# Spare products of 512 columns on TensorE in the weights' stage of a chunk-causal encoder layer

**Profile.** One profiled execution on the slowest core, in us unless ns is written; L12 is line 12 of the kernel. 1 busy time (PEld: TensorE's weight loads), 2 busy tenths in 40 slices (PEclk: granted clock), 3 DMA queues, 4 the chain that ended last, 5 costly groups with the idle time before them and its releaser, 6 DMA issues.

```text
span 914.8 us, 33977 instructions; the slowest of 8 cores (905.8 to 914.8 us)
## 1 busy us (share of the span) xinstructions
PE 870.7 (95%) x12992; PEld 621.2 (68%) x12992; DVE 653.8 (71%) x1265; ACT 588.4 (64%) x1175; POOL 246.2 (27%) x435
## 2 busy tenths in 40 slices
PE   5898999998999989999989999999999999999993
PEld 3687657676777667677667667776777776667751
DVE  3587877675877766877658877777776878678763
ACT  5676676656666766666636776667666576676653
POOL 1000242331322433113433222222222132231245
PEclk8999999999999999999999999999999999999998
DMA  9999977666958998777879676675777757697653
GB/s 275 320 323 285 228 131 137 126 118 110 141 116 131 138 114 155 120 133 142 115 122 154 125 127 139 130 123 119 120 115 122 125 92 125 140 175 134 116 103 106
DMA packets 271152, 134.22 MB, mean 147 GB/s; under 512 B 249360, under 2 KB 257808, under 8 KB 267792
## 3 DMA queue, kind: packets, MB, share of 16 engines
q1 hardware_dynamic: 261632, 125.69, 69.3%
q0 software_dynamic: 9360, 6.36, 6.5%
HBM read 57.22 MB, written 19.94 MB: 84 GB/s over the span
## 4 chain that ended last, share of the span: by engine, by line
PE 82%; DMA 9%; DVE 3%; issue 2%; ACT 1%; POOL 1%; SPq 0%; DVEq 0%; ACTq 0%; POOLq 0%
PE bk L440 34%; PE bk L536 11%; PE bk L435 11%; PE bk L523 6%; PE bk L526 6%; PE scores L475 4%; PE pv L503 4%; PE bk L546 3%; DMA late<-late 3%; PE scores L483 2%; DMA Wg<-wa 2%; DMA yaT<-yb 1%; DMA VC<-wa 1%; DMA xsT<-xsb 1%; DVE nm L840 1%
## 5 line engine op out<-in xcount | busy, mean ns | idle before, releaser
L440 PE MATMUL bk<-xsT,Win 128*128 128x128 bf16 x6336 | 383.0, 220 | 5.7 <-DMA xsT<-xsb 3.0
L440 PEld LDWEIGHTS bk<-xsT,Win 128*128 128x128 bf16 x6336 | 362.1, 98 | 17.8 <-issue 6.4
L660 ACT ACTIVATE Pe<-scores,nm 128x640 bf16<-128x640 f32 (+4 forms) x264 | 199.5, 759 | 111.0 <-DVE nm L840 107.3
L840 DVE TENSOR_REDUCE nm<-scores 128x1 f32<-128x640 f32 (+4 forms) x264 | 198.3, 776 | 49.4 <-PE scores L483 47.3
L536 PE MATMUL bk<-Wg,late 128*128 128x512 bf16 x528 | 124.1, 379 | 4.8 <-DMA late<-late 4.5
L435 PE MATMUL bk<-Win,xsT 128*128 128x512 bf16 x528 | 125.3, 382 | 1.4 <-DVE Win L736 1.4
L988 POOL TENSOR_TENSOR xr<-xr,gt 128x512 f32<-128x512 f32 x66 | 86.5, 1314 | 89.2 <-DVE gt L884 77.1
L951 POOL TENSOR_TENSOR st<-st,cst 128x1 f32<-128x1 f32 x99 | 20.2, 204 | 275.7 <-ACT late L666 123.9
L536 PEld LDWEIGHTS bk<-Wg,late 128*128 128x128 bf16 x528 | 48.9, 98 | 57.9 <-issue 7.0
L435 PEld LDWEIGHTS bk<-Win,xsT 128*128 128x128 bf16 x528 | 48.8, 98 | 52.8 <-issue 3.1
L884 DVE SCALAR_TENSOR_TENSOR gt<-gt,bk 128x512 f32<-128x512 f32 x66 | 44.8, 683 | 49.7 <-ACT gt L677 44.0
(11 more groups left out here) (123 smaller groups left out, 1093.4 us busy)
## 6 DMA issues: line engine op xcount, KB each, us to landing
xr<-xa SPq DMA_DIRECT2D x33, 512.0 KB, 4.6
ya<-xr SPq DMA_DIRECT2D x33, 512.0 KB, 3.2
Wg<-wa SPq DMA_DIRECT2D x8, 1024.0 KB, 10.5
Wout<-wa SPq DMA_DIRECT2D x6, 1024.0 KB, 8.9
...
```

The costliest lines, as they stand in the source:

```text
L440: i = T_.matmul(bank[:, 128 * j:128 * j + 128], lhsT=Win[:, d, f:f + 128], rhs=X[:, d, :], start=(d == 0), stop=(d == 7), skip_group_check ...
L660: S_.activation(out=Pe[:, j % 2, lo // 128:5, e, :], in_=scores_ps[:, e, lo:640].rearrange("p (b k) -> p b k", k=128), func=AF.Exp, bias=n ...
L840: V_.tensor_reduce(out=nm[:, n % 2, h:h + 1], in_=scores_ps[:, e, keys_from(n):640], axis=mybir.AxisListType.X, op=ALU.max, negate=True).t ...
```

**Old kernel.**

| | before |
|---|---|
| median of 3 runs | 917.74 us (913.92 to 921.95) |
| the profiled execution | 915.89 us |
| its span, slowest core (all cores) | 914.8 us (905.8 to 914.8) |
| TensorE, busy share of the span | 870.7 us, 95% |
| VectorE | 653.8 us, 71% |
| ScalarE | 588.4 us, 64% |
| chain that ended last, TensorE's share | 82% |
| chain that ended last, DMA's share | 9% |

**Task.**

```python
def prompt_layer(x, p, norm_in, w_in, conv_w, rel_bias, norm_conv, norm_att, w_out,
                 ple_norm, w_ple_gate, w_ple_proj):
    xn = rmsnorm(x, norm_in)
    h, bg, cg, zc, q, k, v, za = project_in(xn, w_in)        # 1024 -> 8 x 512
    u = cg * h
    u_ext = jnp.pad(u, ((0, 0), (CONV_W - 1, 0), (0, 0)))
    yc = bg * short_conv(u_ext, conv_w, S) * jax.nn.silu(zc)
    ...
    ya = band_attention(qc, k_band, v_band, rel, valid, rel_bias).reshape(B, S, D_ATT)
    ya = ya * jax.nn.silu(za)                                # own chunk of 64 and 8 before it
    x = x + merge_out(yc, ya, norm_conv, norm_att, w_out)
    x = per_layer_embed(x, p, ple_norm, w_ple_gate, w_ple_proj)
    return x, k_state, v_state, conv_state
```

**Change tried.** Six units `D_k.count` are put into TensorE's list, all ahead of the projection `Pv_0`. Each waits for turn k's bank as the unit of that turn will, and then writes `count` products of 128x512 into it, on zeros for k = 0 and on the q weights otherwise. The unit of that turn begins the bank anew later. Turn 0 is `Pq_0`, turn 2 `Pk_0`, turn 5 `Pv_0`. The rest of the list is as before, as are the other engines' programs.

```diff
 PE_ORDER = order("""
-    X_0 X_1 X_2 Pq_0 Pq_1 X_3 Pk_0 Pk_1 S_0 Pk_2 S_0.1 Pv_0 S_0.2 Pv_1 ...
+    X_0 D_0.20 X_1 D_0.3 X_2 D_0.3 Pq_0 Pq_1 X_3 D_2.5 Pk_0 Pk_1 S_0 Pk_2 D_5.5 S_0.1 D_5.5 Pv_0 S_0.2 Pv_1 ...
...
+            def spare(k, count):
+
+                wait_turn(TURNS[k])
+                bank = bank_of(TURNS[k])
+                for _ in range(count):
+                    if k == 0:
+                        T_.matmul(bank[:], lhsT=Pe[:, 0, 0, 0, :], rhs=Pe[:, 0, 0:2].rearrange("p b e k -> p (b e k)"), start=True, stop=True, skip_group_check=True)
+                    else:
+                        T_.matmul(bank[:], lhsT=Win[:, 0, COL["q"]:COL["q"] + 128], rhs=Win[:, 0, COL["q"]:COL["q"] + 512], start=True, stop=True, skip_group_check=True)
+
...
                 if what == "X":
                     transpose_x(n)
+                elif what == "D":
+                    spare(n, j)
```

More of the change, by code:

```diff
@@ L97 @@
 PE_ORDER = order("""
-    X_0 X_1 X_2 Pq_0 Pq_1 X_3 Pk_0 Pk_1 S_0 Pk_2 S_0.1 Pv_0 S_0.2 Pv_1 Ph_0 Ph_1 V_0 S_0.3 Ph_2 V_0.1 Pc_0 Ph_3 S_1 Pc_1 Pc_2 Pa_0 V_0.2 V_0.3 Pa_1 S_1.1 Pk_3 Pc_3 Pq_2 Pb_0 Pa_2 S_1.2 Pb_1 V_1
-    Pz_0 S_1.3 V_1.1 Pz_1 Pv_2 st_0 S_2 Pq_3 Ph_4 st_1 V_1.2 S_2.1 V_1.3 Pq_4 Pb_2 wo_0 S_2.2 Pa_3 wo_0.1 V_2 Pz_2 S_2.3 V_2.1 Pb_3 S_3 Pc_4 V_2.2 wo_1 st_2 Pv_3 V_2.3 wo_1.1 S_3.1 Pz_3 g_0 g_0.1
-    p_0 p_0.1 V_3 S_3.2 Pk_4 wo_2 S_3.3 V_3.1 wo_2.1 Pb_4 V_3.2 g_1 p_1 g_1.1 p_1.1 st_3 S_4 Pv_4 Pa_4 g_2 V_3.3 g_2.1 p_2 S_4.1 Pz_4 Pk_5 V_4 S_4.2 Ph_5 Pc_5 p_2.1 Pv_5 Pa_5 V_4.1 S_4.3 Pq_5 wo_3
@@ L101 @@
-    wo_3.1 st_4 V_4.2 S_5 Pb_5 Pz_5 Pq_6 V_4.3 Ph_6 Pv_6 S_5.1 g_3 p_3 V_5 g_3.1 p_3.1 Pk_6 S_5.2 wo_4 wo_4.1 S_5.3 V_5.1 Pc_6 Pb_6 S_6 Pq_7 Pk_7 V_5.2 Ph_7 st_5 V_5.3 g_4 p_4 g_4.1 p_4.1 S_6.1
-    Pc_7 Pb_7 Pa_6 Pa_7 S_6.2 V_6 V_6.1 wo_5 Pz_6 S_6.3 wo_5.1 Pv_7 S_7 Pz_7 V_6.2 st_6 Pq_8 V_6.3 Pk_8 S_7.1 Ph_8 g_5 p_5 g_5.1 p_5.1 S_7.2 wo_6 wo_6.1 S_7.3 V_7 V_7.1 st_7 Pc_8 Pa_8 S_8 Pb_8
-    Pv_8 V_7.2 V_7.3 Pz_8 Pq_9 Pk_9 S_8.1 g_6 Ph_9 S_8.2 V_8 p_6 g_6.1 p_6.1 S_8.3 wo_7 wo_7.1 S_9 V_8.1 st_8 Pc_9 Pa_9 Pb_9 Pv_9 V_8.2 V_8.3 Pz_9 Pq_10 g_7 S_9.1 p_7 Pk_10 g_7.1 p_7.1 S_9.2 V_9
@@ L104 @@
-    Ph_10 wo_8 S_9.3 wo_8.1 V_9.1 st_9 Pc_10 Pa_10 S_10 Pb_10 Pv_10 V_9.2 V_9.3 Pz_10 Pq_11 g_8 S_10.1 p_8 Pk_11 g_8.1 p_8.1 S_10.2 V_10 Ph_11 wo_9 S_10.3 wo_9.1 V_10.1 st_10 Pc_11 Pa_11 S_11
-    Pb_11 Pv_11 V_10.2 V_10.3 Pz_11 Pq_12 g_9 S_11.1 p_9 Pk_12 g_9.1 p_9.1 S_11.2 V_11 Ph_12 wo_10 S_11.3 wo_10.1 V_11.1 st_11 Pc_12 Pa_12 S_12 Pb_12 Pv_12 V_11.2 V_11.3 Pz_12 Pq_13 g_10 S_12.1
-    p_10 g_10.1 Pk_13 p_10.1 Ph_13 S_12.2 V_12 Pc_13 wo_11 S_12.3 V_12.1 wo_11.1 Pv_13 S_13 Pk_14 V_12.2 Pa_13 Pb_13 V_12.3 st_12 S_13.1 Pz_13 g_11 Pq_14 p_11 g_11.1 S_13.2 V_13 p_11.1 Pv_14 wo_12
@@ L107 @@
-    S_13.3 V_13.1 wo_12.1 st_13 V_13.2 Ph_14 S_14 Pc_14 Pa_14 S_14.1 Pb_14 V_13.3 Pq_15 Pz_14 Pk_15 V_14 g_12 S_14.2 p_12 g_12.1 wo_13 S_14.3 p_12.1 wo_13.1 Ph_15 V_14.1 S_15 V_14.2 st_14 Pv_15
-    Pc_15 S_15.1 Pa_15 V_14.3 Pk_16 S_15.2 Pb_15 Pq_16 V_15 S_15.3 g_13 V_15.1 Pz_15 g_13.1 S_16 wo_14 wo_14.1 st_15 Ph_16 p_13 V_15.2 p_13.1 Pv_16 S_16.1 V_15.3 Pc_16 Pa_16 Pq_17 g_14 V_16 g_14.1
-    p_14 wo_15 S_16.2 wo_15.1 Pb_16 V_16.1 Pz_16 Ph_17 Pc_17 p_14.1 Pa_17 S_16.3 Pk_17 Pb_17 Pv_17 Pz_17 S_17 g_15 V_16.2 st_16 V_16.3 p_15 g_15.1 S_17.1 Ph_18 p_15.1 Pk_18 Pq_18 S_17.2 V_17 wo_16
@@ L110 @@
-    st_17 Pc_18 wo_16.1 S_17.3 V_17.1 Pv_18 Pa_18 S_18 V_17.2 Pb_18 Pz_18 V_17.3 Pq_19 g_16 S_18.1 p_16 g_16.1 Pk_19 p_16.1 S_18.2 Ph_19 wo_17 S_18.3 V_18 wo_17.1 V_18.1 st_18 Pc_19 Pa_19 S_19
-    Pb_19 Pv_19 V_18.2 V_18.3 Pz_19 Pq_20 g_17 S_19.1 p_17 Pk_20 g_17.1 p_17.1 S_19.2 V_19 Ph_20 wo_18 S_19.3 wo_18.1 V_19.1 st_19 Pc_20 Pa_20 S_20 Pb_20 Pv_20 V_19.2 V_19.3 Pz_20 Pq_21 g_18
-    S_20.1 p_18 Pk_21 g_18.1 p_18.1 S_20.2 V_20 Ph_21 wo_19 S_20.3 wo_19.1 V_20.1 st_20 Pc_21 Pa_21 S_21 Pb_21 Pv_21 V_20.2 V_20.3 Pz_21 Pq_22 g_19 S_21.1 p_19 Pk_22 g_19.1 p_19.1 S_21.2 V_21
@@ L113 @@
-    Ph_22 wo_20 S_21.3 wo_20.1 V_21.1 st_21 Pc_22 Pa_22 S_22 Pb_22 Pv_22 V_21.2 V_21.3 Pz_22 Pq_23 g_20 S_22.1 p_20 Pk_23 g_20.1 p_20.1 S_22.2 V_22 Ph_23 wo_21 S_22.3 wo_21.1 V_22.1 st_22 Pc_23
-    Pa_23 S_23 Pb_23 Pv_23 V_22.2 V_22.3 Pz_23 Pq_24 g_21 S_23.1 p_21 Pk_24 g_21.1 p_21.1 S_23.2 V_23 Ph_24 wo_22 S_23.3 wo_22.1 V_23.1 st_23 Pc_24 Pa_24 S_24 Pb_24 Pv_24 V_23.2 V_23.3 Pz_24 Pq_25
-    g_22 S_24.1 p_22 Pk_25 g_22.1 p_22.1 S_24.2 V_24 Ph_25 wo_23 S_24.3 wo_23.1 V_24.1 st_24 Pc_25 Pa_25 S_25 Pb_25 Pv_25 V_24.2 V_24.3 Pz_25 Pq_26 g_23 S_25.1 p_23 Pk_26 g_23.1 V_25 S_25.2 st_25
@@ L116 @@
-    p_23.1 Ph_26 Pc_26 S_25.3 wo_24 V_25.1 wo_24.1 S_26 Pv_26 V_25.2 Ph_27 V_25.3 S_26.1 Pc_27 Pa_26 Pk_27 Pb_26 S_26.2 Pz_26 Pv_27 V_26 S_26.3 V_26.1 Pq_27 g_24 g_24.1 S_27 st_26 V_26.2 wo_25
-    p_24 wo_25.1 S_27.1 p_24.1 Pa_27 V_26.3 Ph_28 Pk_28 S_27.2 V_27 Pc_28 Pb_27 V_27.1 Pz_27 S_27.3 Pq_28 g_25 g_25.1 p_25 S_28 p_25.1 wo_26 V_27.2 Pv_28 Pa_28 wo_26.1 V_27.3 S_28.1 st_27 Pb_28
-    Pz_28 S_28.2 Ph_29 Pq_29 S_28.3 Pc_29 g_26 Pk_29 g_26.1 V_28 wo_27 V_28.1 S_29 p_26 p_26.1 wo_27.1 st_28 V_28.2 Pb_29 S_29.1 Pa_29 V_28.3 Pv_29 Ph_30 S_29.2 Pk_30 Pq_30 V_29 S_29.3 g_27 p_27
@@ L119 @@
-    Pz_29 g_27.1 V_29.1 p_27.1 V_29.2 S_30 Pv_30 Pc_30 st_29 S_30.1 V_29.3 wo_28 Pa_30 S_30.2 wo_28.1 V_30 Pk_31 S_30.3 Pb_30 Pq_31 Pz_30 V_30.1 V_30.2 Ph_31 S_31 Pc_31 g_28 p_28 wo_29 S_31.1
-    g_28.1 V_30.3 Pv_31 wo_29.1 S_31.2 p_28.1 V_31 Ph_32 Pa_31 Pc_32 st_30 S_31.3 Pk_32 V_31.1 Pq_32 Pb_31 S_32 Pz_31 V_31.2 Pb_32 S_32.1 V_31.3 st_31 Pv_32 wo_30 S_32.2 wo_30.1 g_29 S_32.3 V_32
-    p_29 V_32.1 Pa_32 Pz_32 g_29.1 p_29.1 V_32.2 V_32.3 wo_31 st_32 wo_31.1 g_30 p_30 g_30.1 p_30.1 wo_32 wo_32.1 g_31 g_31.1 p_31 p_31.1 g_32 p_32 g_32.1 p_32.1
+    X_0 D_0.20 X_1 D_0.3 X_2 D_0.3 Pq_0 Pq_1 X_3 D_2.5 Pk_0 Pk_1 S_0 Pk_2 D_5.5 S_0.1 D_5.5 Pv_0 S_0.2 Pv_1 Ph_0 Ph_1 V_0 S_0.3 Ph_2 V_0.1 Pc_0 Ph_3 S_1 Pc_1 Pc_2 Pa_0 V_0.2 V_0.3 Pa_1 S_1.1 Pk_3
@@ new lines @@
+    Pc_3 Pq_2 Pb_0 Pa_2 S_1.2 Pb_1 V_1 Pz_0 S_1.3 V_1.1 Pz_1 Pv_2 st_0 S_2 Pq_3 Ph_4 st_1 V_1.2 S_2.1 V_1.3 Pq_4 Pb_2 wo_0 S_2.2 Pa_3 wo_0.1 V_2 Pz_2 S_2.3 V_2.1 Pb_3 S_3 Pc_4 V_2.2 wo_1 st_2 Pv_3
+    V_2.3 wo_1.1 S_3.1 Pz_3 g_0 g_0.1 p_0 p_0.1 V_3 S_3.2 Pk_4 wo_2 S_3.3 V_3.1 wo_2.1 Pb_4 V_3.2 g_1 p_1 g_1.1 p_1.1 st_3 S_4 Pv_4 Pa_4 g_2 V_3.3 g_2.1 p_2 S_4.1 Pz_4 Pk_5 V_4 S_4.2 Ph_5 Pc_5
+    p_2.1 Pv_5 Pa_5 V_4.1 S_4.3 Pq_5 wo_3 wo_3.1 st_4 V_4.2 S_5 Pb_5 Pz_5 Pq_6 V_4.3 Ph_6 Pv_6 S_5.1 g_3 p_3 V_5 g_3.1 p_3.1 Pk_6 S_5.2 wo_4 wo_4.1 S_5.3 V_5.1 Pc_6 Pb_6 S_6 Pq_7 Pk_7 V_5.2 Ph_7
@@ new lines @@
+    st_5 V_5.3 g_4 p_4 g_4.1 p_4.1 S_6.1 Pc_7 Pb_7 Pa_6 Pa_7 S_6.2 V_6 V_6.1 wo_5 Pz_6 S_6.3 wo_5.1 Pv_7 S_7 Pz_7 V_6.2 st_6 Pq_8 V_6.3 Pk_8 S_7.1 Ph_8 g_5 p_5 g_5.1 p_5.1 S_7.2 wo_6 wo_6.1 S_7.3
+    V_7 V_7.1 st_7 Pc_8 Pa_8 S_8 Pb_8 Pv_8 V_7.2 V_7.3 Pz_8 Pq_9 Pk_9 S_8.1 g_6 Ph_9 S_8.2 V_8 p_6 g_6.1 p_6.1 S_8.3 wo_7 wo_7.1 S_9 V_8.1 st_8 Pc_9 Pa_9 Pb_9 Pv_9 V_8.2 V_8.3 Pz_9 Pq_10 g_7 S_9.1
+    p_7 Pk_10 g_7.1 p_7.1 S_9.2 V_9 Ph_10 wo_8 S_9.3 wo_8.1 V_9.1 st_9 Pc_10 Pa_10 S_10 Pb_10 Pv_10 V_9.2 V_9.3 Pz_10 Pq_11 g_8 S_10.1 p_8 Pk_11 g_8.1 p_8.1 S_10.2 V_10 Ph_11 wo_9 S_10.3 wo_9.1
@@ new lines @@
+    V_10.1 st_10 Pc_11 Pa_11 S_11 Pb_11 Pv_11 V_10.2 V_10.3 Pz_11 Pq_12 g_9 S_11.1 p_9 Pk_12 g_9.1 p_9.1 S_11.2 V_11 Ph_12 wo_10 S_11.3 wo_10.1 V_11.1 st_11 Pc_12 Pa_12 S_12 Pb_12 Pv_12 V_11.2
+    V_11.3 Pz_12 Pq_13 g_10 S_12.1 p_10 g_10.1 Pk_13 p_10.1 Ph_13 S_12.2 V_12 Pc_13 wo_11 S_12.3 V_12.1 wo_11.1 Pv_13 S_13 Pk_14 V_12.2 Pa_13 Pb_13 V_12.3 st_12 S_13.1 Pz_13 g_11 Pq_14 p_11 g_11.1
+    S_13.2 V_13 p_11.1 Pv_14 wo_12 S_13.3 V_13.1 wo_12.1 st_13 V_13.2 Ph_14 S_14 Pc_14 Pa_14 S_14.1 Pb_14 V_13.3 Pq_15 Pz_14 Pk_15 V_14 g_12 S_14.2 p_12 g_12.1 wo_13 S_14.3 p_12.1 wo_13.1 Ph_15
@@ new lines @@
+    V_14.1 S_15 V_14.2 st_14 Pv_15 Pc_15 S_15.1 Pa_15 V_14.3 Pk_16 S_15.2 Pb_15 Pq_16 V_15 S_15.3 g_13 V_15.1 Pz_15 g_13.1 S_16 wo_14 wo_14.1 st_15 Ph_16 p_13 V_15.2 p_13.1 Pv_16 S_16.1 V_15.3
+    Pc_16 Pa_16 Pq_17 g_14 V_16 g_14.1 p_14 wo_15 S_16.2 wo_15.1 Pb_16 V_16.1 Pz_16 Ph_17 Pc_17 p_14.1 Pa_17 S_16.3 Pk_17 Pb_17 Pv_17 Pz_17 S_17 g_15 V_16.2 st_16 V_16.3 p_15 g_15.1 S_17.1 Ph_18
+    p_15.1 Pk_18 Pq_18 S_17.2 V_17 wo_16 st_17 Pc_18 wo_16.1 S_17.3 V_17.1 Pv_18 Pa_18 S_18 V_17.2 Pb_18 Pz_18 V_17.3 Pq_19 g_16 S_18.1 p_16 g_16.1 Pk_19 p_16.1 S_18.2 Ph_19 wo_17 S_18.3 V_18
@@ new lines @@
+    wo_17.1 V_18.1 st_18 Pc_19 Pa_19 S_19 Pb_19 Pv_19 V_18.2 V_18.3 Pz_19 Pq_20 g_17 S_19.1 p_17 Pk_20 g_17.1 p_17.1 S_19.2 V_19 Ph_20 wo_18 S_19.3 wo_18.1 V_19.1 st_19 Pc_20 Pa_20 S_20 Pb_20
+    Pv_20 V_19.2 V_19.3 Pz_20 Pq_21 g_18 S_20.1 p_18 Pk_21 g_18.1 p_18.1 S_20.2 V_20 Ph_21 wo_19 S_20.3 wo_19.1 V_20.1 st_20 Pc_21 Pa_21 S_21 Pb_21 Pv_21 V_20.2 V_20.3 Pz_21 Pq_22 g_19 S_21.1 p_19
+    Pk_22 g_19.1 p_19.1 S_21.2 V_21 Ph_22 wo_20 S_21.3 wo_20.1 V_21.1 st_21 Pc_22 Pa_22 S_22 Pb_22 Pv_22 V_21.2 V_21.3 Pz_22 Pq_23 g_20 S_22.1 p_20 Pk_23 g_20.1 p_20.1 S_22.2 V_22 Ph_23 wo_21
@@ new lines @@
```

(9 more changed lines are left out.)

**Forecast.** TensorE was taken to bound the kernel (95% busy); 41 gap-filling products would hold its clock, with about 1.4 us won on v moving work forward and 0 to 1.5 us off the end: 916.8 us, range 911.5 to 921.

**After the run.** New time over old: 1.0084, so slower.

The kernel with the spare products takes 927.02 us, the median of 8 runs, against 919.08 for 8 runs of the kernel before on the same chip. The ratio is 1.0084, 95% interval 1.0059 to 1.0110: slower by 0.8%, and outside the range that was given.

What follows compares the result with a forecast made beforehand.

Steps and rivals of the forecast that it cites:

- The first transposition waits 4.64 us for the scaled tokens: At the kernel's start: TensorE waits 4.64 us there, the gap that the 20 spare products are to fill.
- the sum: Spare products' times against their gaps at the start, and the clock's gains; 0 to 1.5 us expected off the end.
- The 20 products take 4.7 us against a gap of 4.64 us, and the others about as much as their gaps: Ahead of the first projections: 0.24 us a product, so 4.7 us for 20; groups of 3 and 5 take 0.7 and 1.2.
- TensorE stays busy and the clock stays up: In the early gaps: spare products keep TensorE at 2.4 GHz instead of 1.2 GHz, speeding the q and v projections.
- What is won on q is lost before k: Before the k projections: the 2.0 us won on q is lost, as k's weights set its start; the 1.28 us gap grows.
- About 1.4 us won on the two v projections moves later work forward: From the v projection at 35.68 us: TensorE works back to back, so 0.73 us there and as much on the next v.
- the forecast gain: At the kernel's end: 0 to 1.5 us off, as only part of the early gain reaches it.
- The strongest way to the other side: First gap: 20 products at 0.38 us each take 7.6 us, 3.0 past it, delaying copies, conversions and weights; 920.7 us.
- So TensorE stays busy and the clock stays up, and next to nothing is delayed.: In the early gaps: the spare products take about as long as the gaps they fill, so the clock holds almost without delay.

**Why the prediction was wrong.**

The forecast was 916.8 us, range 911.5 to 921, an effect of 0 to 1.5 us to the faster side; measured were 927.02 us, slower by 0.84% (0.59 to 1.10%).

**The main cause of the outcome** is not the work of the spare products but the 82 instructions that they add to TensorE's program. They move all later work by 82 instructions against TensorE's own instruction fetches, which come as 16 KB transfers, one for about every 257 instructions in the traces. With the same 41 products cut to one column each, so that nearly no work was left, the kernel still took 0.74% more (0.55 to 0.92%). With the change whole and 87 one-column products beside it, which fill the addition up to 256 instructions, the ratio was 0.9992 (0.9962 to 1.0021). With 338 instructions of one-column products, 82 over a whole block of 256, it was 1.0065, and with 256 of them 1.0026. The mean of the eight cores' spans says the same with less scatter: 5.7 us longer with 82 instructions of one-column products and 5.3 with 338, but 1.1 with 256 of them and 1.3 with the filled-up change.

Point by point:

- *The first transposition waits 4.64 us for the scaled tokens.* It is the second; the first ran at 10.44 us, right behind the 16 products at the start. The 20 products stand between the two, so the sum is not touched.
- *The 20 products take 4.7 us against a gap of 4.64 us, and the others about as much as their gaps.* Right: 4.48, 0.81 and 1.24 us.
- *TensorE stays busy and the clock stays up.* Right on seven of eight cores: the granted clock over the first 40 us was 1.00, against 0.84 to 0.87 before; q took 3.73 us instead of 5.71 and v 1.89 instead of 2.62. On one core the clock still fell, at 25 us, behind a wait of 2.4 us of the transposition ahead of k. The Trainium skill (TensorE: Matmul & The Clock Gate, "Part 1: The HAM clock gate") sets the clock by how busy the array has lately been, 1.2 GHz idle and 2.4 busy; the trace agrees, 0.50 and 1.00.
- *What is won on q is lost before k.* Right: the wait before k grew from 1.28 to 2.10 us on the core shown.
- *About 1.4 us won on the two v projections moves later work forward.* Wrong. The next projection, h, now waited 0.77 us for its weights and started at 42.54 us instead of 41.11. Full spares and one-column spares were equally late by then (0.9 us each at 40 us), though only the first had the clock. Against 41 one-column products, the products of 512 columns with their held clock changed nothing that the intervals can tell (1.0084 and 1.0074), nor did they with the addition filled up to 256 instructions (0.9992, against 1.0026 with one-column products alone): the first blocks wait for weights here, and no time won by the clock can be told. With only the 15 products ahead of k and v, the ratio was 0.9993 (0.9975 to 1.0011) and the mean span 1.3 us shorter than before. That is the size of the forecast gain, but the 30 instructions move the fetches too, and the two were not parted.
- *The strongest way to the other side: the 20 products run at 0.38 us each, 3.0 us past their gap.* It did not happen; they ran at 4.48 / 20 = 0.22 us.
- *"So TensorE stays busy and the clock stays up, and next to nothing is delayed."* This is the step that failed. The sum held only the time in which the products run. That instructions without work move the rest of the program against its fetches had no term and no rival. With nearly no work in them it was worth 0.74%, against a sum of at most 0.16%.

What the traces show of the way: each core has 132 transfers that transpose the exponentials, about one every 7 us, with a median of 4.3 us from the issue's start to the last landing, and the products with the values wait for them. One of them, near 190 us, took 4.9 to 5.4 us on the eight cores before, with the next fetch 0.5 to 0.7 us behind its issue's start, and TensorE waited for none. In the change that fetch came 3.1 to 4.1 us behind the issue's start, while the data moved; the transfer took 6.1 to 7.1 us and TensorE waited 1.23 to 2.77 us on every core. Cut to one column, or with 338 instructions, the wait was there again on all eight cores; filled up to 256 instructions, it was gone on seven of eight. Nor is it this transfer alone: of those behind 115 us, 5.4% took over 4.5 us from the end of the issue in the change, 4.8% and 5.0% with 82 and 338 instructions of one-column products, but 3.3% before, and 3.0% and 3.8% in the two kernels filled up to 256. With the 26 products alone it was 5.0% as well, and with the 15 alone 2.9%.

TensorE's waits of over 0.3 us between 100 and 890 us sum up to 8.1 us a core before, and to 10.9 in the change, 11.5 and 12.3 with 82 and 338 instructions of one-column products, and 7.4 with 256 of them. The profiled execution of the filled-up change does not fit: it has 11.5 us, in an execution that took 3.4 us more than that kernel's median. So the times over many runs show that the loss goes with the place in the block; the waits of single executions only agree with it in part.

What stays open: that fetches delay transposing transfers is inferred from where they fall and what waits appear, not shown by taking a fetch away, and which part of the DMA path they contend for was not tried. One late transfer does not set the total: with 26 products alone the wait near 190 us was there on seven of eight cores, at a ratio of 1.0007 and a mean span 2.1 us longer. Of the block of 256 only a few places were tried (0, 30, 52 and 82 over), so how the time depends on the place in between is not known. All kernels with spares were some 2 us behind the one profiled execution of before by 64 us, and part of the 0.26% with 256 one-column instructions may be that; it was not followed up.
